# A GLU product with its weights stationary, a state turned ahead of the value product, a norm behind the first output unit, in an encoder step on eight cores

## The chip, the cores and the metric
The kernel runs on one Trainium2 chip, on all 8 of its cores. Every core owns 80 tokens and reads all weights: it computes keys, values and S5 inputs of all 512 prompt tokens and of its stream (528 rows), and everything else for its 80 tokens. The metric is the device time of the slowest core, in microseconds (us). Engines: PE is TensorE, DVE VectorE, ACT ScalarE, POOL GpSimd, SP SyncE, whose queue loads the weights.

## The reference, cut
One layer: a combined input projection feeds an mLSTM (4 heads, matrix memory c) and an S5 group (complex diagonal states); their outputs meet in one output projection, and an FFN follows.

```python
proj = h @ p['w_in']                          # q, k, v, output gate, input gate, forget gate, u
num = jnp.einsum('bhts,bhsv->bthv', s, v) + jnp.einsum('bht,bhvd,bthd->bthv', g_inter, c0, q)
h   = num / scale                             # scale from the normaliser: the last column of the products
c_new = decay[..., None, None] * c0 + jnp.einsum('bhs,bshv,bshd->bhvd', ws, v, k)
...
hn = hs * lax.rsqrt(jnp.mean(hs * hs, axis=-1, keepdims=True) + EPS) * g_mh
out_a = (hn * jax.nn.sigmoid(og)).reshape(bt, seqlen, D_A)
z = jax.nn.gelu(ys)                           # ys: output of the S5 scan
gate = jax.nn.sigmoid(z @ p['w_glu'] + p['b_glu'])
out_b = z * gate
mix = jnp.concatenate([out_a, out_b], axis=-1) @ p['w_out']
```
D_MODEL is 2048, w_glu 1024 x 1024, w_out 2048 x 2048; 512 prompt tokens and 8 running streams of 16 tokens. A core owns 64 prompt tokens and the 16 of one stream (OWN = 64, DSEQ = 16, TO = 80).

## The kernel before
**Weight units.** All large weights come in units of 1 MB, 128 partitions x 2048 numbers, numbered in the order of use: 0 to 3 keys, 4 to 11 S5 inputs (U_S5), 12 to 31 v, q and output gate (U_V), 32 to 35 w_glu (U_GLU), 36 to 51 w_out (U_OUT), from 52 the FFN (U_FFN). SyncE loads unit n into a ring of raw slots (3 slots before unit 32, later 10 to 13) as soon as a semaphore frees the slot: most often unit_done, which PE raises behind each unit. Ring slots of the later part lie over memory that the first part has left, so the load of unit 41 also waits for y_done (BLOCKS).

**Splitting.** Products have to be exact to float32, so each operand is split in two float32r parts: ACT writes hi (line 1159), DVE writes lo = raw - hi (line 1559), each in two instructions of 1024 columns a unit. Three products then make one: hi by hi, hi by lo, lo by hi. hi and lo have rings of their own, freed by unit_done. Each engine executes its instructions in the order in which they are written, and what stands behind a waiting instruction waits as well.

**Order of the S5 input part.** Between the PE work of the units 6 to 12 stand side jobs by the table SIDE: "powers k" are eight transposes (line 746) of the input powers bpw of step k, which DVE computes for even k (powers_of, six operations at lines 491 to 500, out of 128 x 512 tiles) and POOL for odd k; powers_of(k) first waits until PE has done the transposes of powers k - 2. "steps k" (line 772) turns inputs with them. powers 4 stands at (10, 1), powers 5 at (10, 3). On DVE, powers_of(4) stood behind the rows of the gates (up to line 1793), lo(11) and the gates' scans (lines 1798 to 1803).

**The GLU and output stage.** PE computes y of the S5 scan (line 978), the value product of the mLSTM over the core's own tokens (line 988, 4 heads x 4 tiles of time, in PSUM banks 2 to 5), turns the keys (line 995), and then multiplies z by w_glu with row_unit (line 672): the tile of z, 128 x 80, stands as the weights, and 512 columns of w_glu move, so that the result is token-major, 80 x 512 in a bank. Behind the second GLU unit it turns c0n, the running stream's matrix memory (line 1013), which ACT loads from its queue behind the sigmoid of the output gate (line 1428: 512 KB, rows of 512 B); behind the third it adds the stream's part to the numerator (lines 1020 and 1021), for which ACT copies the turned memory to cts (line 1438). The four banks' gate is copied out (glu_row, line 1455), turned back to channel-major by eight transposes (line 1027), and passed through the sigmoid into gates (line 1462). DVE multiplies by z (ob), ACT and DVE split that into ot_hi and ot_lo. Ahead of them on DVE and ACT stands the norm of the heads (lines 1899 to 1913), whose result og PE turns behind the third output unit (line 1049). wide_unit (line 658) runs the output units and the FFN; the order of the 16 tiles in w_out is OUT_TILES, first tiles 8 to 15, those of the S5 group, which are all ready at once by ob_lo, then 0 to 7.

c0n is needed again in the FFN's first part, where the memory is decayed and the new outer product added.

Of the kernel before, what the change touches and what calls it, by code (L numbers as in the profile page):

```python
# [8 lines left out]
F32 = mybir.dt.float32  # L9
# [8 lines left out]
P = 128  # L18
# [43 lines left out]
KB = 1024  # L62
# [29 lines left out]
OUT_BANK = [0, 1, 6, 7]  # L92

# [80 lines left out]
def build(nc, a, o):  # L174
# [138 lines left out]
    c0n = at("c0n", [P, 2 * H, P], M + 48.75 * KB)  # L313
    dt = at("dt", [P, PT, H, OWN], M + 79.75 * KB)
# [11 lines left out]
    z_hi = at("z_hi", [P, 8, TO], X2 + 18.5 * KB, F32R)  # L326
    z_lo = at("z_lo", [P, 8, TO], X2 + 21 * KB, F32R)
# [6 lines left out]
    glu_row = at("glu_row", [TO, 2, 512], X2)  # L334
# [21 lines left out]
    with ExitStack() as ctx:  # L356
# [64 lines left out]
        glu_evac, glu_turned = sem("glu_evac"), sem("glu_turned")  # L421
# [103 lines left out]

        def va_tile(t, h):

            return va[h // 2][:, (t + 1) % TT if h < 2 else t, h % 2, :]
# [9 lines left out]
        s5_state = {0: a["state_s5_re"], 1: a["state_s5_im"]}  # L538
        N_SMALL = 20
# [4 lines left out]
        def _(sp):  # L544
            def load(n):
# [82 lines left out]
        def _(pe):  # L628
# [353 lines left out]

            pe.wait_ge(ones_ready, 1)
            pe.wait_ge(v_stored, 2 * TT)
# [16 lines left out]

            for n in range(U_GLU, U_OUT):
                c, j = divmod(n - U_GLU, 2)
                if n == U_GLU:
                    pe.wait_ge(z_lo_ready, 1)
                    pe.wait_ge(kw_ready, 2)
                row_unit(n, psum[0:TO, c, :], (z_hi, z_lo), slice(0, TO), 4 * j, j == 0, j == 1
                         ).then_inc(unit_done, 1)
                if n == U_GLU + 1:

                    pe.wait_ge(c0_loaded, 16)
                    for b in range(2 * H):
                        m = pe.transpose(psum[:, 6 + b // 4, P * (b % 4):P * (b % 4 + 1)], c0n[:, b, :], ident[:])
                    m.then_inc(c0_turned, 1)
                if n == U_GLU + 2:
                    pe.wait_ge(qg_ready, 1)
                    pe.wait_ge(cts_ready, 3)
                    for h in range(H):
                        out = psum[OWN:TO, 2 + h, 0:VA1]
                        pe.matmul(out, pt_s[:, h, :], va_tile(PT, h)[0:DSEQ, :], start=True, stop=False)  # L1020
                        m = pe.matmul(out, qg[:, h, :], cts[:, h, :], start=False, stop=True)
                    m.then_inc(num_done, 1)

            def turn_gate(c):
                pe.wait_ge(glu_evac, c + 1)
                for k in range(4):
                    m = pe.transpose(psum[:, c, TO * k:TO * (k + 1)], glu_row[:, c, P * k:P * (k + 1)],
                                     ident[0:TO, 0:TO])
                m.then_inc(glu_turned, 1)

            turn_gate(0)
            turn_gate(1)

            def out_bank(c):
                if c < 2:
                    pe.wait_ge(gate_ready, 4 * c + 4)

            for i, k in enumerate(OUT_TILES):
                if k == 8:
                    pe.wait_ge(ob_lo, 1)  # L1040
# [4 lines left out]
                if i == 2:  # L1045
# [93 lines left out]
        def _(act):  # L1139
# [288 lines left out]
            act.dma_start(c0n[:], a["state_mlstm_c"][0, 0].rearrange("h (v p) d -> p (h v) d", v=2)  # L1428
                          ).then_inc(c0_loaded, 16)
            act.wait_ge(z_in, 1)  # L1430
            after(act.activation(z[:], z[:], ACT.Gelu_apprx_tanh))
            act.activation(z_hi[:], z[:], ACT.Copy).then_inc(z_hi_ready, 1)
# [3 lines left out]
            act.wait_ge(c0_turned, 1)  # L1436
            for b in range(2):
                act.activation(cts[:, 2 * b:2 * b + 2, 0:DV], psum[:, 6 + b, :].rearrange("p (h v) -> p h v", h=2),
                               ACT.Copy).then_inc(cts_ready, 1)
            hi(U_GLU + 3)  # L1440
            hi(U_OUT)

# [6 lines left out]
            m.then_inc(head_sums, 1)  # L1449
            act.wait_ge(head_mean, 1)  # L1450
            act.activation(head[:, 2, :], head[:, 1, :], ACT.Sqrt).then_inc(head_root, 1)

            def glu_copy(c):
                act.wait_ge(unit_done, U_GLU + 2 * c + 2)
                act.activation(glu_row[:, c, :], psum[0:TO, c, :], ACT.Copy).then_inc(glu_evac, 1)

            glu_copy(0)
            glu_copy(1)
            for c in range(2):
                act.wait_ge(glu_turned, c + 1)  # L1460
                for b in range(4 * c, 4 * c + 4):
                    act.activation(gates[:, b, :], psum[:, c, TO * (b % 4):TO * (b % 4 + 1)], ACT.Sigmoid,
                                   bias=chan[:, b, R_BGLU:R_BGLU + 1]).then_inc(gate_ready, 1)
            for q in range(2):
                act.wait_ge(ob_ready, q + 1)
# [787 lines left out]
```

## Time and profile before

| | us |
|---|---|
| median of 3 runs | 1006.0 |
| lowest, highest | 1004.37, 1042.88 |
| the profiled execution | 1000.71 |
| span of its slowest core (core 0) | 998.9 |
| spans of the cores 0 to 7 | 998.9, 986.6, 976.5, 998.1, 976.3, 997.5, 996.0, 984.7 |
| PE busy | 873.0 (87%) |
| DVE busy | 654.9 (66%) |
| ACT busy | 507.5 (51%) |
| POOL busy | 237.6 (24%) |

All views are of core 0. The page lists, for the whole span, what each engine did and the chain of work that ended last. The chain, followed over time, names for each stretch what had to end before the next could begin. A timeline lists an engine's instructions with the idle time ahead of each in square brackets and what released it.

### The profile page before, as it was taken

How to read it: one execution, taken by the hardware profiler on the slowest of the kernel's cores; microseconds unless marked ns; L12 is line 12 of the kernel's file. 1: busy time of each engine (PE TensorE's matmuls, PEld its weight loads, DVE VectorE, ACT ScalarE, POOL GpSimd, SP SyncE). 2: the span in 40 equal slices, each digit the busy share in tenths (PEclk: the TensorE clock that was granted, in tenths of full speed). 3: DMA queues.
4: the chain of work that ended last, by engine and by line, in shares of the span. 5: the costliest groups of instructions: out<-in, count | busy, mean ns of one | idle time of the engine just before them, and what ended most of it. 6: DMA issues, size and time to landing. Idle time of an engine off the chain costs nothing.

```text
span 998.9 us, 11567 instructions; the slowest of 8 cores (976.3 to 998.9 us)
## 1 busy us (share of the span) xinstructions
PE 873.0 (87%) x4481; PEld 626.1 (63%) x4481; DVE 654.9 (66%) x857; ACT 507.5 (51%) x667; POOL 237.6 (24%) x446
## 2 busy tenths in 40 slices
PE   1599999978988997887578989998999998999986
PEld 1477999867766765665335466665666665666553
DVE  1555385463316877456456678787888887888875
ACT  1534234323223443321466566775777775768763
POOL 0000693043975979850000100000000000000001
PEclk9799999998999999798879989998999998999988
DMA  9964147631142344675927998999999999999990
GB/s 152 166 80 121 44 63 65 69 59 43 43 85 85 84 120 126 93 126 185 342 92 261 298 341 281 341 345 339 333 346 342 332 345 342 329 340 341 331 360 28
DMA packets 57329, 205.28 MB, mean 206 GB/s; under 512 B 16065, under 2 KB 17285, under 8 KB 40426
## 3 DMA queue, kind: packets, MB, share of 16 engines
q1 hardware_dynamic: 55246, 199.84, 69.5%
q0 software_dynamic: 800, 3.09, 1.1%
q10 hardware_dynamic: 1228, 1.61, 0.5%
q8 instruction: 35, 0.57, 0.2%
q14 instruction: 20, 0.16, 0.1%
HBM read 202.71 MB, written 1.82 MB: 205 GB/s over the span
## 4 chain that ended last, share of the span: by engine, by line
PE 70%; DMA 14%; DVE 9%; ACT 4%; issue 1%; SPq 0%; POOL 0%; POOLq 0%; ACTq 0%; DVEq 0%
PE psum L658 38%; PE psum L691 19%; DMA raw<-in_w_in 5%; DMA xrow<-in_x_rows 4%; PE psum L672 3%; DMA c0n<-in_state_mlstm_c 3%; DVE lo L1559 2%; DMA raw<-in_w_down 2%; PE psum L701 2%; ACT hi L1159 2%; DVE ud_lo L1691 1%; PE psum L746 1%; PE psum L737 1%; PE psum L755 1%; DVE ud_hi L1687 1%
## 5 line engine op out<-in xcount | busy, mean ns | idle before, releaser
L1559 DVE TENSOR_TENSOR lo<-raw,hi 128x1024 fp32r<-128x1024 f32 (+1 forms) x384 | 441.9, 1195 | 231.4 <-ACT hi L1159 230.8
L1159 ACT ACTIVATE hi<-raw 128x1024 fp32r<-128x1024 f32 (+1 forms) x384 | 370.9, 1017 | 203.6 <-PE psum L658 106.3
L691 PE MATMUL psum<-hi,xt_hi 128*128 128x512 f32 x320 | 137.4, 429 | 26.3 <-DVE lo L1559 17.1
L658 PE MATMUL psum<-hi,ht_hi 128*80 128x512 f32 x352 | 139.0, 395 | 3.1 <-DVE ht_lo L1991 1.7
L658 PE MATMUL psum<-hi,ht_lo 128*80 128x512 f32 x352 | 138.7, 394 | 0.0
L658 PE MATMUL psum<-lo,ht_hi 128*80 128x512 f32 x352 | 138.5, 394 | 0.0
L691 PE MATMUL psum<-hi,xt_lo 128*128 128x512 f32 x320 | 131.7, 411 | 0.0
L691 PE MATMUL psum<-lo,xt_hi 128*128 128x512 f32 x320 | 130.8, 409 | 0.0
L691 PEld LDWEIGHTS psum<-hi,xt_hi 128*128 128x128 f32 x320 | 78.6, 245 | 39.2 <-DVE lo L1559 13.1
L2204 POOL TENSOR_TENSOR xres<-xres,mix 80x512 f32<-80x512 f32 x3 | 4.2, 1405 | 394.6 <-DVE mix L2032 394.6
L691 PEld LDWEIGHTS psum<-lo,xt_hi 128*128 128x128 f32 x320 | 78.1, 244 | 9.4
L691 PEld LDWEIGHTS psum<-hi,xt_lo 128*128 128x128 f32 x320 | 78.7, 246 | 7.9
L658 PEld LDWEIGHTS psum<-hi,ht_hi 128*80 128x80 f32 x352 | 52.3, 149 | 33.5 <-ACT hid L1528 2.8
L658 PE MATMUL psum<-hi,h_hi 128*80 128x512 f32 x176 | 71.9, 409 | 0.0
L658 PE MATMUL psum<-hi,h_lo 128*80 128x512 f32 x176 | 71.6, 407 | 0.0
L658 PE MATMUL psum<-lo,h_hi 128*80 128x512 f32 x176 | 71.4, 405 | 0.0
L658 PEld LDWEIGHTS psum<-lo,ht_hi 128*80 128x80 f32 x352 | 52.4, 149 | 29.2 <-issue 0.5
L658 PEld LDWEIGHTS psum<-hi,ht_lo 128*80 128x80 f32 x352 | 52.3, 149 | 28.8 <-issue 0.4
L658 PEld LDWEIGHTS psum<-hi,h_hi 128*80 128x80 f32 x176 | 27.5, 156 | 15.2 <-issue 1.9
L658 PEld LDWEIGHTS psum<-lo,h_hi 128*80 128x80 f32 x176 | 27.2, 154 | 15.5 <-issue 2.1
L658 PEld LDWEIGHTS psum<-hi,h_lo 128*80 128x80 f32 x176 | 27.2, 155 | 15.1 <-issue 1.6
L672 PE MATMUL psum<-hi,xt_hi 128*80 128x512 f32 (+1 forms) x80 | 32.4, 404 | 4.6 <-DVE lo L1559 4.5
(393 smaller groups left out, 1133.6 us busy)
## 6 DMA issues: line engine op xcount, KB each, us to landing
raw<-in_w_down SPq DMA_DIRECT2D x44, 1024.0 KB, 23.3
raw<-in_w_in SPq DMA_DIRECT2D x32, 1024.0 KB, 9.6
raw<-in_w_gate SPq DMA_DIRECT2D x32, 1024.0 KB, 13.8
raw<-in_w_up SPq DMA_DIRECT2D x32, 1024.0 KB, 16.5
raw<-in_w_out SPq DMA_DIRECT2D x16, 1024.0 KB, 9.0
raw<-in_w_gate SPq DMA_DIRECT2D x16, 768.0 KB, 17.5
raw<-in_w_up SPq DMA_DIRECT2D x16, 768.0 KB, 18.1
xrow<-in_x_rows SPq DMA_DIRECT2D x4, 1024.0 KB, 32.0
```

The lines of the kernel that those rows point to most:

```text
L658: m = pe.matmul(psum[0:TO, banks[c], :], row_tiles[rp][:, tile, :], w[wp][:, 512 * c:512 * (c + 1)], start=(first and wp == 0 and rp == 0) ...
L672: m = pe.matmul(out, rows[rp][:, k0 + k, cols], w[wp][:, 512 * k:512 * (k + 1)], start=(first and k == 0 and wp == 0 and rp == 0), stop=(l ...
L691: m = pe.matmul(psum[:, V_BANK[t], :], rows(rp, 4 * j + k, t), w[wp][:, 512 * k:512 * (k + 1)], start=(j == 0 and k == 0 and wp == 0 and r ...
L701: m = pe.matmul(psum[0:3 * DSEQ, V_BANK[PT], :], xs[:, 2 * j + k // 2, first:first + 3 * DSEQ], w[wp][:, 512 * k:512 * (k + 1)], start=(j ...
L737: m = pe.matmul(psum[:, OWN_BANK[h], 0:HALF], gate_parts[:, GP * k:GP * k + P], xt[rp][:, k, HALF * h:HALF * (h + 1)], start=(k == 0 and r ...
L746: m = pe.transpose(psum[:, r, P * q:P * (q + 1)], bpw[k % 2][:, r, q, :], ident[:])
L755: m = pe.matmul(psum[64 * b:64 * b + 64, 1, STEPS * g:STEPS * (g + 1)], u_row[i // 4][:, first:first + GI, :].rearrange("p i q -> p (i q)" ...
L1159: act.activation(hi_of(n)[:, half], raw_of(n)[:, half], ACT.Copy).then_inc(hi_ready, 1)
L1559: dve.tensor_tensor(lo_of(n)[:, half], raw_of(n)[:, half], hi_of(n)[:, half].bitcast(F32), ALU.subtract).then_inc(lo_ready, 1)
L1687: dve.tensor_copy(ud_hi[k % 2][rows, q, :], u_own[rows, k, :]).then_inc(ud_hi_ready, 1)
L1691: m = dve.tensor_tensor(ud_lo[k % 2][rows, q, :], u_own[rows, k, :], ud_hi[k % 2][rows, q, :].bitcast(F32), ALU.subtract)
L2204: pool.tensor_tensor(xres[:, 512 * c:512 * (c + 1)], xres[:, 512 * c:512 * (c + 1)], mix[:, 512 * c:512 * (c + 1)], ALU.add).then_inc(y_re ...
```

## The change
Four things are changed.

- powers_of(4) on DVE is written ahead of lo(11) and the scans, where it stood behind them.
- The memory of the running stream is loaded twice. POOL loads it into a new tile, c0_first, in its second own-token step of the scan; PE turns it right behind y, into banks 2 and 3, ahead of the value product, whose heads now run in the order 2, 3, 0, 1, since heads 0 and 1 want the banks that ACT has yet to copy to cts. POOL loads c0n itself behind that turn, and DVE waits for it (c0_loaded, 32) before the decay. The load of unit 41 on SP waits for the turn as well.
- The GLU product has the weights stationary: a tile of w_glu, 128 x 128, against zz, which holds z_hi and z_lo side by side (160 columns) for the hi part of the weights, and z_hi alone (80 columns) for their lo part. The result is channel-major, in eight places of four banks (GLU_PLACE), its two halves are summed by an ACT copy and a DVE addition, and the eight transposes and glu_row fall away. The gate of tiles 8 to 11 can be finished while the second half of w_glu runs; ob_lo counts the two halves. The stream's part of the numerator now stands behind all four GLU units.
- The norm of the heads stands on ACT and DVE behind the gate's work and the first three output units' splits, and PE turns og behind the fifth output unit (i == 4) instead of the third.

The core of the diff:

```diff
@@ DVE, gates
             after(dve.tensor_tensor(li, li, x, ALU.add))
+            powers_of(4)
             lo(11)
...
-            powers_of(4)
             lo(12)
@@ SP, load of unit 41
                         sp.wait_ge(y_done, BLOCKS)
+                        sp.wait_ge(c0_turned, 1)
@@ PE, behind y
+            pe.wait_ge(v_stored, 2 * TT)
+            pe.wait_ge(c0_loaded, 16)
+            for b in range(2 * H):
+                m = pe.transpose(psum[:, 2 + b // 4, P * (b % 4):P * (b % 4 + 1)], c0_first[:, b, :], ident[:])
+            m.then_inc(c0_turned, 1)
...
-            for h in range(H):
+            for h in (2, 3, 0, 1):
+                if h == 0:
+                    pe.wait_ge(cts_ready, 3)
@@ PE, GLU
+            pe.wait_ge(z_lo_ready, 1)
+            pe.wait_ge(kw_ready, 2)
             for n in range(U_GLU, U_OUT):
                 c, j = divmod(n - U_GLU, 2)
-                row_unit(n, psum[0:TO, c, :], (z_hi, z_lo), slice(0, TO), 4 * j, j == 0, j == 1
-                         ).then_inc(unit_done, 1)
-                if n == U_GLU + 1:
-                    pe.wait_ge(c0_loaded, 16)
...
+                w = parts_of(n)
+                pe.wait_ge(lo_ready, 2 * n + 2)
+                for b in range(4 * c, 4 * c + 4):
+                    bank, first = GLU_PLACE[b]
+                    for k in range(4):
+                        tile_cols = slice(512 * k + P * (b % 4), 512 * k + P * (b % 4 + 1))
+                        pe.matmul(psum[:, bank, first:first + 2 * TO], w[0][:, tile_cols],
+                                  zz[:, 4 * j + k, :, :].rearrange("p r t -> p (r t)"),
+                                  start=(j == 0 and k == 0 and first == 0), stop=False)
+                        m = pe.matmul(psum[:, bank, first:first + TO], w[1][:, tile_cols], zz[:, 4 * j + k, 0, :],
+                                      start=False, stop=(j == 1 and k == 3 and b % 4 >= 2))
+                m.then_inc(unit_done, 1)
...
-            turn_gate(0)
-            turn_gate(1)
@@ PE, output units
-                if k == 8:
-                    pe.wait_ge(ob_lo, 1)
+                if k in (8, 12):
+                    pe.wait_ge(ob_lo, k // 4 - 1)
...
-                if i == 2:
+                if i == 4:
@@ ACT
+            act.wait_ge(c0_turned, 1)
+            for b in range(2):
+                act.activation(cts[:, 2 * b:2 * b + 2, 0:DV], psum[:, 2 + b, :].rearrange("p (h v) -> p h v", h=2),
+                               ACT.Copy).then_inc(cts_ready, 1)
             act.wait_ge(y_done, BLOCKS)
...
             hi(U_GLU + 3)
+            glu_copy(0)
             hi(U_OUT)
+            gate_part(0)
+            ob_copy(0)
+            glu_copy(1)
+            hi(U_OUT + 1)
+            gate_part(1)
+            hi(U_OUT + 2)
+            ob_copy(1)
@@ DVE
+            gate_sums(0)
+            lo(U_OUT)
+            gate_product(0)
+            gated_lo(0)
+            gate_sums(1)
+            lo(U_OUT + 1)
+            gate_product(1)
+            lo(U_OUT + 2)
+            gated_lo(1)
@@ DVE, decay of the memory
             dve.wait_ge(cs_done, 1)
+            dve.wait_ge(c0_loaded, 32)
@@ POOL, own-token steps
+                if t == 1:
+                    pool.wait_ge(own_dve, 1)
+                    pool.dma_start(c0_first[:], c0_rows).then_inc(c0_loaded, 16)
...
+            pool.wait_ge(c0_turned, 1)
+            pool.dma_start(c0n[:], c0_rows).then_inc(c0_loaded, 16)
             pool.wait_ge(unit_done, U_GLU)
```

How the instructions stand before and after, by engine. First VectorE around lo(11) (rows are the gates' rows, bpw the input powers, lo_2 the low part of unit 11). Before:

```order
L1793 TENSOR_TENSOR rows_173<-rows_173,rows_175 4x528
L1559 TENSOR_TENSOR lo_2_79<-raw_2_76,hi_1_81 128x1024 x2
L1798 SCALAR_TENSOR_TENSOR rows_177<-rows_174,ident 4x512
L1799 SCALAR_TENSOR_TENSOR rows_176<-rows_174,rows_173 4x512
L1798 SCALAR_TENSOR_TENSOR rows_177<-rows_174,ident 4x16
L1799 SCALAR_TENSOR_TENSOR rows_176<-rows_174,m0s,rows_173 4x16
L1801 TENSOR_TENSOR rows_175<-rows_177,rows_176 4x528
L1802 TENSOR_TENSOR rows_174<-rows_173,rows_177 4x528
L1803 TENSOR_SCALAR rows_173<-rows_175,m0s 4x16
L491 TENSOR_TENSOR bpw_156<-lbp,bbar 128x4x64 x2
L491 TENSOR_TENSOR btmp_160<-lbp,bbar 128x4x64 x2
L497 TENSOR_TENSOR bpw_156<-bpw_156,btmp_160 128x512
```

After:

```order
L1811 TENSOR_TENSOR rows_173<-rows_173,rows_175 4x528
L492 TENSOR_TENSOR bpw_156<-lbp,bbar 128x4x64 x2
L492 TENSOR_TENSOR btmp_160<-lbp,bbar 128x4x64 x2
L498 TENSOR_TENSOR bpw_156<-bpw_156,btmp_160 128x512
L492 TENSOR_TENSOR bpw_156<-lbp,bbar 128x4x64 x2
L492 TENSOR_TENSOR btmp_160<-lbp,bbar 128x4x64 x2
L501 TENSOR_TENSOR bpw_156<-bpw_156,btmp_160 128x512
L1577 TENSOR_TENSOR lo_2_79<-raw_2_76,hi_1_81 128x1024 x2
L1817 SCALAR_TENSOR_TENSOR rows_177<-rows_174,ident 4x512
L1818 SCALAR_TENSOR_TENSOR rows_176<-rows_174,rows_173 4x512
L1817 SCALAR_TENSOR_TENSOR rows_177<-rows_174,ident 4x16
L1818 SCALAR_TENSOR_TENSOR rows_176<-rows_174,m0s,rows_173 4x16
```

The six powers operations moved from behind the scans to a place ahead of lo_2; nothing else moved.

Second, TensorE from the end of y to the start of the GLU (cdiag: y; va and dt: value product; kk: keys). Before:

```order
L978 MATMUL psum<-su_b,cdiag 32x80 x10
L988 MATMUL psum<-va_127,dt 64x257 x8
L988 MATMUL psum<-va_128,dt 64x257 x8
L995 MATMUL psum<-ident,kk 128x128 x8
L672 MATMUL psum<-hi_0_108,z_hi 80x512
L672 MATMUL psum<-hi_0_108,z_lo 80x512
L672 MATMUL psum<-lo_0_95,z_hi 80x512
```

After:

```order
L985 MATMUL psum<-su_b,cdiag 32x80 x10
L993 MATMUL psum<-ident,c_first 128x128 x8
L1003 MATMUL psum<-va_128,dt 64x257 x8
L1003 MATMUL psum<-va_127,dt 64x257 x8
L1010 MATMUL psum<-ident,kk 128x128 x8
L1027 MATMUL psum<-zz,hi_0_108 128x160
L1030 MATMUL psum<-zz,lo_0_95 128x80
L1027 MATMUL psum<-zz,hi_0_108 128x160
```

The turn of c_first stands behind y, the value product begins with the heads of va_128, and the GLU's weights are tiles of hi and lo with z (zz) moving.

Third, ScalarE from y on (og: output gate, cts: the turned memory, u_own: the gate). Before:

```order
L1426 ACT_TABLE_LOAD
L1426 ACTIVATE og<-psum 80x512 x2
L1428 DMA c0n<-in_state_mlstm_c 128x8x128
L1431 ACT_TABLE_LOAD
L1431 ACTIVATE z<-z 128x640
L1432 ACTIVATE z_hi<-z 128x640
L1159 ACTIVATE hi_0_108<-raw_0_82 128x1024 x2
L1159 ACTIVATE hi_1_109<-raw_1_83 128x1024 x2
L1159 ACTIVATE hi_2_110<-raw_2_84 128x1024 x2
L1438 ACTIVATE cts<-psum 128x2x256 x2
L1159 ACTIVATE hi_0_108<-raw_3_85 128x1024 x2
L1159 ACTIVATE hi_1_109<-raw_4_86 128x1024 x2
```

After:

```order
L1434 ACTIVATE cts<-psum 128x2x256 x2
L1438 ACT_TABLE_LOAD
L1438 ACTIVATE og<-psum 80x512 x2
L1441 ACT_TABLE_LOAD
L1441 ACTIVATE z<-z 128x640
L1442 ACTIVATE zz<-z 128x8x80
L1167 ACTIVATE hi_0_108<-raw_0_82 128x1024 x2
L1167 ACTIVATE hi_1_109<-raw_1_83 128x1024 x2
L1167 ACTIVATE hi_2_110<-raw_2_84 128x1024 x2
L1167 ACTIVATE hi_0_108<-raw_3_85 128x1024 x2
L1458 ACTIVATE u_own<-psum 128x240
L1458 ACTIVATE u_own<-psum 128x80
L1167 ACTIVATE hi_1_109<-raw_4_86 128x1024 x2
```

The copy to cts moved from behind the third hi of the GLU to the front, ahead of both table loads, and the DMA left ACT's queue.

## Rows read from the trace of the kernel before
**Rows 1.** The page, part 4: the chain that ended last, by engine

```profile
PE 70%; DMA 14%; DVE 9%; ACT 4%; issue 1%; SPq 0%; POOL 0%; POOLq 0%; ACTq 0%; DVEq 0%
```

**Rows 2.** TensorE's timeline: start, us, engine, line, operation, xcount [idle before]

```profile
202.56 1.03 PE L746 MATMUL psum<-ident,bpw 128*128 128x128 f32 x8
...
218.21 0.39 PE L691 MATMUL psum<-lo,xt_hi 128*128 128x512 f32 x1
228.56 1.94 PE L746 MATMUL psum<-ident,bpw 128*128 128x128 f32 x8 [9.96 <-DVE bpw L500]
```

**Rows 3.** The chain of waits: start us, us, what

```profile
230.50 4.60 PE psum L691 x12
...
236.18 3.15 PE psum L691 x12
```

**Rows 4.** VectorE's timeline, around lo(11) and powers 4

```profile
213.53 3.73 DVE L1559 TENSOR_TENSOR lo<-raw,hi 128x1024 fp32r<-128x1024 f32 x2 [7.80 <-ACT hi L1159]
...
224.09 0.74 DVE L491 TENSOR_TENSOR bpw<-lbp,bbar 128x256 f32<-128x256 f32 x2
...
227.72 0.69 DVE L500 TENSOR_TENSOR bpw<-bpw,btmp 128x512 f32<-128x512 f32 x1
```

**Rows 5.** GpSimd's timeline: the end of powers 5, and of the own-token steps

```profile
221.46 1.82 POOL L500 TENSOR_TENSOR bpw<-bpw,btmp 128x512 f32<-128x512 f32 x1
...
441.44 0.19 POOL L2172 COPY fin<-su_b 128x12 f32<-128x12 f32 x1
```

**Rows 6.** The chain of waits, from y to the tenth output unit and on

```profile
470.13 3.95 PE psum L978 x128
...
474.24 25.77 DMA c0n<-in_state_mlstm_c
...
500.05 1.97 PE psum L1013 x8
...
514.20 1.65 DVE og L1913 x4
515.85 2.27 DVE lo L1559 x2
...
520.41 10.34 PE psum L658 x36
...
535.17 18.19 PE psum L658 x72
...
555.70 8.51 PE psum L658 x36
```

**Rows 7.** TensorE's timeline: value product, keys, start of the GLU, numerator

```profile
473.96 7.15 PE L988 MATMUL psum<-va,dt 128*64 128x257 f32 x32
481.05 1.09 PE L995 MATMUL psum<-ident,kk 128*128 128x128 f32 x8
483.98 0.43 PE L672 MATMUL psum<-hi,z_hi 128*80 128x512 f32 x1 [1.84 <-issue]
...
505.69 0.60 PE L1020 MATMUL psum<-va,pt_s 16*16 16x257 f32 x2
...
509.43 0.61 PE L1021 MATMUL psum<-cts,qg 128*16 128x257 f32 x2
```

**Rows 8.** ScalarE's timeline behind y

```profile
474.15 1.28 ACT L1426 ACT_TABLE_LOAD   x1 [13.79 <-PE psum L978]
...
478.60 0.74 ACT L1432 ACTIVATE z_hi<-z 128x640 fp32r<-128x640 f32 x1
```

**Rows 9.** The chain of waits: gate inputs, scores, a load in the FFN

```profile
103.39 8.00 PE psum L737 x64
...
425.10 1.73 PE psum L832 x16
...
924.10 22.99 DMA raw<-in_w_down
```

**Rows 10.** Windows: us; busy of PE, PEld, DVE, ACT, POOL; clock; DMA share; GB/s

```profile
500.00:540.00 40.00, 30.47 (x123) 18.01 (x124) 21.91 (x39) 24.94 (x48) 0.00 (x0) 0.82 0.42 158
```

More of the change, by code:

```diff
@@ L1015, in _ @@
[L1015 to L1029, printed above, removed]
@@ L1034, in out_bank @@
+                m.then_inc(unit_done, 1)
+            pe.wait_ge(qg_ready, 1)
+            pe.wait_ge(cts_ready, 3)
+            for h in range(H):
+                out = psum[OWN:TO, 2 + h, 0:VA1]
+                pe.matmul(out, pt_s[:, h, :], va_tile(PT, h)[0:DSEQ, :], start=True, stop=False)
+                m = pe.matmul(out, qg[:, h, :], cts[:, h, :], start=False, stop=True)
+            m.then_inc(num_done, 1)
             def out_bank(c):
-                if c < 2:
-                    pe.wait_ge(gate_ready, 4 * c + 4)
+                pe.wait_ge(glu_evac, c % 2 + 1)
@@ L1427, in _, with gate_part, ob_copy, glu_copy @@
                                ACT.Sigmoid).then_inc(og_ready, 1)
-            act.dma_start(c0n[:], a["state_mlstm_c"][0, 0].rearrange("h (v p) d -> p (h v) d", v=2)
-                          ).then_inc(c0_loaded, 16)
             act.wait_ge(z_in, 1)
             after(act.activation(z[:], z[:], ACT.Gelu_apprx_tanh))
-            act.activation(z_hi[:], z[:], ACT.Copy).then_inc(z_hi_ready, 1)
+            act.activation(zz[:, :, 0, :], z[:], ACT.Copy).then_inc(z_hi_ready, 1)
+            def gate_part(c):
+                act.wait_ge(glu_evac, c + 1)
+                for b in range(4 * c, 4 * c + 4):
+                    act.activation(gates[:, b, :], gates[:, b, :], ACT.Sigmoid,
+                                   bias=chan[:, b, R_BGLU:R_BGLU + 1]).then_inc(gate_ready, 1)
+            def ob_copy(q):
+                act.wait_ge(ob_ready, q + 1)
+                act.activation(ot_hi[:, 8 + 4 * q:12 + 4 * q, :], ob[:, 4 * q:4 * q + 4, :],
+                               ACT.Copy).then_inc(ob_hi, 1)
+            def glu_copy(c):
+                act.wait_ge(unit_done, U_GLU + 2 * c + 2)
+                for first, n, bank in glu_parts(c):
+                    v = psum[:, bank, 0:2 * TO * n].rearrange("p (k r t) -> p k r t", k=n, r=2)
+                    m = act.activation(gates[:, first:first + n, :], v[:, :, 1, :], ACT.Copy)
+                m.then_inc(glu_copied, 1)
             hi(U_GLU)
@@ L1449, in _ @@
             m.then_inc(head_sums, 1)
+            hi(U_OUT + 3)
             act.wait_ge(head_mean, 1)
             act.activation(head[:, 2, :], head[:, 1, :], ACT.Sqrt).then_inc(head_root, 1)
[L1453 to L1465, printed above, removed]
-                act.activation(ot_hi[:, 8 + 4 * q:12 + 4 * q, :], ob[:, 4 * q:4 * q + 4, :],
-                               ACT.Copy).then_inc(ob_hi, 1)
-            hi(U_OUT + 1)
-            hi(U_OUT + 2)
+            hi(U_OUT + 4)
+            hi(U_OUT + 5)
+            hi(U_OUT + 6)
             for q in range(2):
@@ L1475, in _ @@
                 m.then_inc(oat_hi, 1)
-            for n in range(U_OUT + 1, U_FFN):
+            for n in range(U_OUT + 5, U_FFN):
                 if n == U_OUT + 12:
@@ L1892, in _, with gate_sums, gate_product, gated_lo @@
                 lo(n)
+            def gate_sums(c):
+                dve.wait_ge(glu_copied, c + 1)
+                for first, n, bank in glu_parts(c):
+                    v = psum[:, bank, 0:2 * TO * n].rearrange("p (k r t) -> p k r t", k=n, r=2)
+                    m = dve.tensor_tensor(gates[:, first:first + n, :], gates[:, first:first + n, :], v[:, :, 0, :],
+                                          ALU.add)
+                m.then_inc(glu_evac, 1)
+            def gate_product(q):
+                dve.wait_ge(gate_ready, 4 * q + 4)
+                half = slice(4 * q, 4 * q + 4)
+                dve.tensor_tensor(ob[:, half, :], z[:, half, :], gates[:, half, :], ALU.mult).then_inc(ob_ready, 1)
+            def gated_lo(q):
+                dve.wait_ge(ob_ready, q + 1)
+                dve.wait_ge(ob_hi, q + 1)
+                tiles = slice(8 + 4 * q, 12 + 4 * q)
+                dve.tensor_tensor(ot_lo[:, tiles, :], ob[:, 4 * q:4 * q + 4, :], ot_hi[:, tiles, :].bitcast(F32),
+                                  ALU.subtract).then_inc(ob_lo, 1)
+            gate_sums(0)
[7 more added lines that the diff above has]
+            gated_lo(1)
             f, mean = head[:, 3, :], head[:, 1, :]
@@ L1934, in _ @@
                 m.then_inc(oat_lo, 1)
-            lo(U_OUT + 3)
             weigh_keys(2, 2)
             weigh_keys(3, 3)
-            for n in range(U_OUT + 4, U_OUT + 9):
+            for n in range(U_OUT + 7, U_OUT + 9):
                 lo(n)
```

37 lines of the change are left out of this document (11 added, 26 removed).

## The prediction, made before the changed kernel ran

> **What bounds the kernel now.** I read the page first: the chain that ended last is TensorE for 70% of the span, and DMA for 14% [rows 1]. TensorE works through weight units of 1 MB in a fixed order, so what shortens the span is an idle stretch of TensorE or slower work on it, as long as the weights keep up. Then the timelines around the two edited places, and the chain across them. The first place is a wait of 9.96 us before the input powers of step 4, released by VectorE [rows 2]. The second is the GLU stage: the chain jumps from the y products to a DMA of 25.77 us, the running streams' matrix memory c0n, and comes back to TensorE at 500.05 [rows 6]; the output units begin at 520.41 [rows 6]. A stretch that starts after a wait also runs slowly at first: eight transposes that take 1.03 us elsewhere take 1.94 us behind the first wait [rows 2], and the twelve products after them 4.60 us where the next twelve take 3.15 [rows 3]. Those slow stretches go with the waits.
>
> **Part A, powers of step 4 ahead of lo(11).** TensorE's last product before the wait starts at 218.21, and the transposes start at 228.56 [rows 2]. What it waits for are six VectorE operations from 224.09 to 228.4, about 4.3 us [rows 4], which stand behind lo(11) at 213.53 and the gate scans [rows 4]. Ahead of lo(11) VectorE was idle for 7.80 us, from 205.73, waiting for ScalarE's hi [rows 4]. The moved operations need the transposes of powers 2, which TensorE starts at 202.56 and ends by 203.6 [rows 2]. So they run from 205.7 to 210.1, in the hole, 3.4 us before lo(11) could start. I cost them at nothing; without the hole they would delay lo(11) and the scans by 4.3 us. TensorE then goes on at 218.6. Next late could be powers 5, on GpSimd: its last operation ends at 223.3 [rows 5]. TensorE wants it after the transposes (1.0), a unit (2.9), the input steps (1.1) and another unit (2.9), at about 226.5, so 3 us are left. Later loads are issued on a finished unit, and move along. The gain is the wait 10.0, the transposes 1.94 − 1.03 = 0.9, and the products 4.60 − 3.15 = 1.5: **12.4 us**.
>
> **Part B, the stream state.** c0_first is issued by GpSimd in its second own-token step, long before y, and turned right after y. GpSimd ends its steps at 441.6 [rows 5] and the y products begin at 470.13 [rows 6], so the issue (I estimate 1 us, as for any queue entry of its kind) is covered by 28 us. The load may share the DMA engines with one weight load there: 0 to 2 us, taken as 0. The second load, into c0n, comes after the turn, on GpSimd's queue; VectorE wants it only in the decay of the memory, behind the output units, and GpSimd's small load behind it (n_old) is wanted late too. SyncE's thirteenth early ring slot waits for the turn also, and every later weight load is queued behind it; this costs 2 us of a queue that then has time (below). VectorE and ScalarE lose their waits for the turn.
>
> TensorE: y ends at 474.1 [rows 6]. The eight transposes take 1.97 us at the slow rate of their row [rows 6] (to 476.1), the value product 7.1 and the keys 1.1 [rows 7]: 484.3. ScalarE sets the start of the GLU: before, it began the sigmoid at 474.15 and z_hi at 478.60 [rows 8], and TensorE the GLU at 483.98, last waiting 1.84 us [rows 7]. Now the two copies of the turned state (1.1 us, after 476.1) stand ahead, so its chain is 3.0 us late, and the GLU starts at 487.1.
>
> **Part C, the GLU product.** 4 units of 32 instructions: 64 products with 160 moving columns, 64 with 80, all with a 128x128 tile of weights. No row shows a product of this number format with so few columns. From below: 64 gate-input products of 264 columns take 8.00 us, 0.125 each, and 16 products of another format, with 128x128 weights and 64 columns, 1.73 us, 0.108 each [rows 9]. The first is the price of 264 columns, the second one of loading 128 columns of weights, as 64 columns cost no less than this. From above: the value product, 32 instructions of 257 columns in 7.1 us [rows 7], two to a product, is 0.444 per product, 1.73 ns for a column. At that rate 160 and 80 columns cost 0.277 and 0.138, 0.415 a pair. So 128 instructions cost 128 × 0.108 = 13.8 us, or 64 × 0.415 = 26.6 us. I take 13.8, as the inputs' format is that of the 0.125 row, whose rate is 0.47 ns a column. The GLU ends at 500.9.
>
> The Trainium skill ("TensorE: Matmul & The Clock Gate", section "Back-to-back issue gap") puts a stream of weight load and product at 128 columns at about 81 ns each. By it, 128 instructions are an estimated 10.4 us, and the whole change would be worth 3.4 us more; no row here shows so short a spacing with a full tile, and I stay with 0.108.
>
> The stream numerator follows: before it ran from 505.69 to 509.97, 4.3 us [rows 7]. The gate's copy, sums, sigmoid, product and splits run behind it and under the second half of the GLU; by the durations that they had they end by about 501 for the first half. The eight transposes of the gate (1 us) and their copies are gone. The output units start at 505.3 instead of 520.41 [rows 6]: **15.1 us**.
>
> **Part D, the norm behind the first output units.** From 520.41 the chain shows 36 products in 10.34 us, a wait until 535.17, and 72 products in 18.19 us: 33.0 us for nine units, to 553.4 [rows 6]. At the undisturbed rate of 8.51 us for 36 [rows 6] nine units take 25.5. The heads' norm stood in front of them: from the numerator's end, 510.0, to 515.85, 5.8 us, and one unit's lo behind it took 2.27 [rows 6, 7]. Now it begins at 505.3, with up to two units of lo in front of and inside it: 505.3 + 5.8 + 2 × 2.3 = 515.7, while TensorE asks only behind five units, at 505.3 + 14.2 = 519.5. With 0.9 for the eight transposes and about 2 for waits on lo of units 40 and 41, which now queue behind the norm, nine units take 28.4. **4.5 us**.
>
> **Does the weight supply follow?** At 924.10 the chain holds a weight load of 22.99 us [rows 9], so by then the ring's lead is used up and the FFN's weights set the pace. A gain ahead of it counts only if DMA had idle time there. Between 500 and 540 the DMA share is 0.42, so 23.2 us idle [rows 10], more than parts B to D take (19.6). They pass.
>
> **Sum.** 12.4 + 15.1 + 4.5 = 32.0. The profiled execution took 1000.71 us by the table, so it would take 968.7. Its time is 5.3 us under the median of the runs shown, 1006.0; the lowest of those is 1004.4. I set the forecast against the mean of these three, 1003.7: 1003.7 − 32.0 = **972 us**.
>
> **The rivals.** *R1, narrow products are slow.* The GLU costs 26.6 us, by the rate of the value product, or 27.6, by the weight rate at half clock: the transposes took 1.97 us after a wait, and this stage has a wait of 3 us before the GLU. For it speaks that no product of this format has under 264 columns in the trace; against it, that the format's rate is level at 0.125 for 264. It costs 12.8 us: 984.5. The Trainium skill (same page, "A second HAM failure mode: psum-queue depth-cycling") describes small pauses between groups that send the clock up and down; that is the half-clock form of this rival, and the waits above are of that kind.
> *R2, the weights don't follow.* If the DMA idle time can't be used, since the ring's slots come free too late, parts B to D shrink by some 12 us, to 984. Against it stands the 0.42.
> *R3, part A is swallowed.* Powers 5 on GpSimd, with 3 us of slack, or the loads of the next input units take over the wait; at worst all 12.4 are gone: 984. Against it: TensorE's order and the loads' triggers move together.
> *R4, the other side: slower.* One mechanism: the narrow products run at the slow rate and at half clock, 0.83 a pair, 53 us for the stage. That is 39 more than I take, 1011. It decides from (13.8 + 32.0) / 64 = 0.72 us a pair. Against it: long stretches of products recover the full clock here within a unit [rows 3].
>
> **Numbers.** Forecast 0.56, R1 0.26, R2 0.06, R3 0.09, R4 0.03. A measurement here tells 2% apart, 20 us: faster means under 984 to 986. R1, R2 and R3 lie on that line and are halved: faster 0.77, same 0.20, slower 0.03. The forecast's own range is 963 to 980. Its low end has the products at the column rate alone, 64 × (160 + 80) × 0.47 ns = 7.2 us [rows 9], 6.6 less, and none of the 2 us of waits in Part D. Its high end has 2 us of load conflict, a lost lead of 3 us at powers 5, and 3 us of waits in the gate's chain. The range for all reaches over R1 to R3, to 988, and leaves out R4 and mixtures.
>
> **What would show it.** Part A: the wait before the transposes of powers 4 is gone, and unit 10 ends 12 us earlier. Part B: no DMA in the chain between y and the output units, the transposes next to y. Part C: the 128 products take 13 to 15 us; at 26 it is R1, and the granted clock of the stretch tells which form. Part D: no wait over 1 us in the first five output units. Supply: the chain's last DMA piece is not longer than 23 us. The forecast is wrong if the GLU takes over 20 us, or if the gap of part A comes back within the next units.

## The result, and the profile after

| | before | after |
|---|---|---|
| median, us | 1024.22 (4 runs) | 990.7 (4 runs) |
| lowest, highest | 1004.37, 1042.88 | 989.79, 991.85 |
| profiled execution | 1000.71 | 991.85 |

The ratio after to before is 0.9843, 95% interval 0.9808 to 0.9879. Two of the four runs of before (1042.45 and 1042.88) fell into a disturbed state of the chip and are left out of it; the medians of the table are not comparable for that reason. Against the 1003.7 that the prediction started from, the kernel became 13.0 us faster, not 32; by the ratio it is 15.8 us of 1003.7, with an interval of 12 to 19. 990.7 lies above the forecast's own range, 963 to 980, and above the wider one, to 988.

The page of the changed kernel, its first line and its part 4:

```profile
span 990.0 us, 11724 instructions; the slowest of 8 cores (969.4 to 990.0 us)
...
PE 69%; DMA 10%; DVE 7%; SPq 7%; ACT 4%; issue 2%; POOL 0%; POOLq 0%; ACTq 0%; DVEq 0%
```

The 7% of SPq stand in the first 60 us of the span, ahead of every place that was edited. The slowest core is now core 6. The spans of the cores, from the view of all cores (span, and mean granted clock of TensorE):

```profile
core 0: 971.4 us, clock 0.946
core 1: 983.1 us, clock 0.939
core 2: 985.0 us, clock 0.943
core 3: 970.5 us, clock 0.942
core 4: 988.8 us, clock 0.941
core 5: 969.4 us, clock 0.947
core 6: 990.0 us, clock 0.934
core 7: 972.7 us, clock 0.943
```

Four cores lie near 971 and four between 983 and 990, so the stages are compared on the slowest core of each kernel. The table is worked out from the timelines of each profiled execution: the start of ScalarE's hi of unit 12, the start of the first y product, of the first output product, and the end of the 108th output product, which ends nine output units.

| slowest core of | to hi of unit 12 | to y | to the output units | nine output units | rest of the span |
|---|---|---|---|---|---|
| before (core 0) | 243.1 | 227.0 | 50.3 | 33.0 | 445.5 |
| after (core 6) | 232.5 | 231.5 | 50.4 | 28.5 | 447.1 |

Parts A and D are there, 10.6 and 4.5 us (part A is 11.6 in the mean of the eight cores, as hi of unit 12 starts at 229.5 to 232.5, where it started at 241.2 to 243.2). The stage between them, for which the prediction wrote 15.1 us less, has not moved at all.

**Part A.** VectorE's timeline of the changed kernel, around lo(11), and the chain of waits over the place where the 9.96 us of [rows 2] stood (start us, us, what):

```profile
207.88 0.76 DVE L492 TENSOR_TENSOR bpw<-lbp,bbar 128x256 f32<-128x256 f32 x2
...
211.54 0.69 DVE L501 TENSOR_TENSOR bpw<-bpw,btmp 128x512 f32<-128x512 f32 x1
215.58 3.80 DVE L1577 TENSOR_TENSOR lo<-raw,hi 128x1024 fp32r<-128x1024 f32 x2 [3.35 <-ACT hi L1167]
```

```profile
217.57 3.15 PE psum L698 x12
220.72 0.87 PE psum L753 x8
221.60 2.95 PE psum L698 x12
...
263.32 10.69 DMA raw<-in_w_in
```

The six powers operations run from 207.88 to 212.2, in the idle time ahead of lo(11), of which 3.35 us are left; the transposes (L753) follow the input steps at 220.72, and at full speed, 0.87 against the 1.94 of [rows 2]. The last line belongs to the pairs of cores, below.

**From y to the output units.** The chain of the changed kernel, answering to [rows 6]:

```profile
464.00 3.99 PE psum L985 x128
467.99 1.04 PE psum L993 x8
...
513.46 0.97 PE psum L1040 x2
514.43 15.90 PE psum L665 x60
530.33 0.56 PE psum L1057 x8
...
531.77 11.08 PE psum L665 x48
```

No DMA is left in it, the turn of the state follows y directly and takes 1.04 us, and there is no wait between the first five output units (60 products in 15.90 us), the turn of og and the next four. What fills the 50 us instead stands in TensorE's timeline (in square brackets the idle time ahead), which answers to [rows 7]:

```profile
476.02 1.09 PE L1010 MATMUL psum<-ident,kk 128*128 128x128 f32 x8
480.04 0.31 PE L1027 MATMUL psum<-zz,hi 128*128 128x160 f32 x1 [2.92 <-DVE kw L1904]
480.19 0.24 PE L1030 MATMUL psum<-zz,lo 128*128 128x80 f32 x1
480.26 0.32 PE L1027 MATMUL psum<-zz,hi 128*128 128x160 f32 x1
...
480.86 0.24 PE L1030 MATMUL psum<-zz,lo 128*128 128x80 f32 x1
480.93 0.45 PE L1027 MATMUL psum<-zz,hi 128*128 128x160 f32 x1
481.17 0.35 PE L1030 MATMUL psum<-zz,lo 128*128 128x80 f32 x1
481.33 0.48 PE L1027 MATMUL psum<-zz,hi 128*128 128x160 f32 x1
481.61 0.35 PE L1030 MATMUL psum<-zz,lo 128*128 128x80 f32 x1
481.75 0.48 PE L1027 MATMUL psum<-zz,hi 128*128 128x160 f32 x1
```

and in the windows of the GLU and of the numerator (length, busy time of PE, PEld, DVE, ACT, POOL, granted clock, DMA share, GB/s):

```profile
480.00:481.00 1.00, 0.96 (x9) 0.99 (x9) 1.00 (x2) 1.00 (x2) 0.00 (x0) 0.98 1.00 418
481.00:507.00 26.00, 26.00 (x123) 25.68 (x122) 9.74 (x12) 7.61 (x14) 0.00 (x0) 0.50 0.51 182
507.00:514.40 7.40, 7.40 (x17) 0.93 (x15) 6.08 (x8) 5.38 (x11) 0.00 (x0) 0.50 0.28 101
514.40:518.50 4.10, 4.10 (x11) 2.51 (x11) 1.13 (x7) 1.88 (x8) 0.00 (x0) 0.50 0.87 334
518.50:525.00 6.50, 6.50 (x29) 4.18 (x29) 4.38 (x9) 5.53 (x7) 0.00 (x0) 1.00 0.62 178
```

For four pairs of products the start of one pair and the next lie 0.22 us apart. From 480.93 on it is 0.43 us, and the granted clock is 0.50, the lower of TensorE's two levels, 1.2 GHz. TensorE is busy for all of the 26.0 us that follow, and the clock does not come back; the numerator, 4.3 us before, then takes 7.7 (506.7 to 514.4) at the same level. The clock is back 4.1 us into the output units, whose products move 512 columns: it was at the lower level for 37.5 us in all, without a gap in TensorE's work.

### The profile page after: what moved, and what is told of

Read it like the earlier page. It is cut to its first block, busy times and chain, and to the rows that moved or that the text cites. A ratio compares the mean times of both kernels' runs of the same rounds, so it can differ in the third digit from the quotient of the medians.

```text
span 990.0 us, 11724 instructions; the slowest of 8 cores (969.4 to 990.0 us)
## 1 busy us (share of the span) xinstructions
PE 888.4 (90%) x4553; PEld 642.5 (65%) x4553; DVE 655.2 (66%) x862; ACT 506.3 (51%) x668; POOL 237.7 (24%) x448
## 4 chain that ended last, share of the span: by engine, by line
PE 69%; DMA 10%; DVE 7%; SPq 7%; ACT 4%; issue 2%; POOL 0%; POOLq 0%; ACTq 0%; DVEq 0%
PE psum L665 39%; PE psum L698 16%; DMA raw<-in_w_in 8%; SPq L579 5%; PE psum L679 3%; DMA raw<-in_w_down 2%; DVE lo L1577 2%; ACT hi L1167 2%; PE psum L1027 2%; PE psum L708 2%; PE psum L1030 1%; SPq L582 1%; PE psum L744 1%; PE psum L762 1%; PE psum L795 1%
## 5 line engine op out<-in xcount | busy, mean ns | idle before, releaser
L665 PEld LDWEIGHTS psum<-lo,h_hi 128*80 128x80 f32 x176 | 26.7, 152 | 15.2 <-issue 1.2
```

What stands on the lines that cost most here:

```text
L665: m = pe.matmul(psum[0:TO, banks[c], :], row_tiles[rp][:, tile, :], w[wp][:, 512 * c:512 * (c + 1)], start=(first and wp == 0 and rp == 0) ...
```

## The experiments

Theory 1: the narrow products themselves bring the clock down. Theory 2: the wait ahead of the GLU brings it down. The first four kernels separate them, and part A from the rest.

**Part A alone.**

```diff
             after(dve.tensor_tensor(li, li, x, ALU.add))
+            powers_of(4)
             lo(11)
...
-            powers_of(4)
             lo(12)
```

> The kernel before, with the powers of step 4 ahead of lo(11) and nothing else. Theory (part A holds in full): ScalarE's hi of unit 12 starts near 230.5 on every core instead of 241 to 243, the stretches behind it keep their lengths (hi of unit 12 to y 216 to 232, y to the output units 40 to 51), and the time is 12 us less than before, ratio 0.988. Rival (swallowed): hi of unit 12 is early, but hi of unit 12 to y grows by 8 to 12 us on every core, and the ratio is 0.995 or more.

Measured: ratio 0.9881 (0.9859 to 0.9904). The hi of unit 12 starts between 230.0 and 232.6 on all cores (before 241.2 to 243.2), hi of unit 12 to y takes 217 to 233. Part A is worth 12 us on the chip on which the kernel before took 1006 to 1010, and hi of unit 12 to y does not take it back.

**The old form of the GLU product in the changed kernel.**

```diff
-                        pe.matmul(psum[:, bank, first:first + 2 * TO], w[0][:, tile_cols],
-                                  zz[:, 4 * j + k, :, :].rearrange("p r t -> p (r t)"),
...
+                row_unit(n, psum[0:TO, c, :], (zz[:, :, 0, :], zz[:, :, 1, :]), slice(0, TO), 4 * j, j == 0, j == 1
+                         ).then_inc(unit_done, 1)
+                if n == U_GLU + 2:
+                    turn_gate(0)
...
+            turn_gate(1)
```

> The changed kernel with the GLU product in its old form: z as the weights, 512 columns of w_glu moving, eight transposes of the gate; numerator between the last GLU unit and the second turn. Theory 1 (the narrow products themselves bring the clock down): here it stays at full speed, the four units take 11.1 us plus 0.5 for a turn, the numerator 4.3, y to the output units is 33 us instead of 50.4, and the time is about 974. Theory 2 (the 6.4 us wait before y and the 2.9 us wait before the GLU bring it down, whatever is multiplied): the four units take about 20 us at half clock, the numerator 7.7, y to output units 45, time about 986.

Measured: ratio 0.9673 (0.9645 to 0.9700), y to the output units 32.7 to 34.0 us. That is the time that theory 1 gave, but not its reason: on seven of eight cores units and turn took 13.2 us, on one 11.7. The clock did fall, to 0.52 in the windows of core 2, and was at 1.00 again some 4 us after the start of the GLU. So the clock falls behind the wait here too, on seven cores, and with products of 512 columns it comes back; on core 3, behind the same wait of 2.92 us, it stayed at 1.00. There units and turn took 11.7 us, less than the 14.5 that the narrow products take at full clock (below); but the nine output units then took 29.3 us, 2.0 more than they do behind narrow products at full clock.

**256 moving columns.** All GLU products move 256 columns; the columns beyond zz are not used.

```diff
-GLU_PLACE = [(0, 0), (0, 160), (0, 320), (6, 0), (1, 0), (1, 160), (1, 320), (7, 0)]
+GLU_PLACE = [(0, 0), (0, 256), (6, 0), (6, 256), (1, 0), (1, 256), (7, 0), (7, 256)]
...
+                            m = pe.matmul(psum[:, bank, first:first + 256], w[wp][:, tile_cols],
+                                          zz_all[:, at_k:at_k + 256], start=(wp == 0 and j == 0 and k == 0 and first == 0),
```

> The changed kernel with 256 columns moving in each GLU product instead of 160 and 80 (the extra columns are not used). Theory 1a (the price per column doubles and the clock falls only for narrow products): 0.12 us an instruction, 128 of them 15 to 16 us, granted clock 1.0, y to the output units 37 us, time near 977. Theory 1b (weights changed with each product set rate and clock, whatever the width): 256 columns cost 0.24 at full clock, over 30 us, and the time is 995 or more. Theory 2 (the waits bring the clock down): 0.21 to 0.24 each at half clock, about 28 us, no better than the changed kernel.

Measured: ratio 0.9711 (0.9672 to 0.9750), the GLU 16.7 us on seven cores and 15.2 on one, y to the output units 36.0 to 37.4. Two lines of core 0's timeline, at full clock:

```profile
493.96 0.28 PE L1030 MATMUL psum<-zz_all,lo 128*128 128x256 f32 x1
494.07 0.28 PE L1030 MATMUL psum<-zz_all,hi 128*128 128x256 f32 x1
```

0.117 us from start to start for 256 columns. In the changed kernel at full clock a pair of 160 and 80 columns takes 0.22, 0.11 a product: 96 and 176 columns more cost next to nothing. Theory 1a gave the time, but neither its doubled price of a column, against which the weight loads of the next kernel speak, nor its clock of 1.00: the clock fell on seven cores and came back 4.1 to 4.8 us after the start, as in the row form. At the lower level its products start 0.213 us apart, as far as those of the changed kernel, half of whose 0.43 a pair this is.

**The wait filled.** The value product of head 1 is computed twice more between the keys and the GLU.

```diff
+            for again in range(2):
+                for t in range(PT):
+                    pe.matmul(psum[0:OWN, 3, 0:VA1], dt[:, t, 1, :], va_tile(t, 1), start=(t == 0), stop=(t == PT - 1))
             pe.wait_ge(z_lo_ready, 1)
```

> The changed kernel with the value product of one head computed twice more between the keys and the GLU, which fills TensorE's 2.9 us wait (3.6 us of work; the result is the same). Theory 1 (the narrow products bring the clock down): the clock falls again within the first ten products, the GLU takes 26 us, the time is that of the changed kernel or 1 us more. Theory 2 (the wait brings it down): the GLU runs at full clock, 0.222 a pair, 14.2 us, the numerator 4.3, and the time is about 976.

Measured: ratio 0.9687 (0.9652 to 0.9722), 14.5 us for the GLU on every core, y to the output units 35.1 to 35.9. Timeline and window of core 0:

```profile
476.02 3.68 PE L1019 MATMUL psum<-va,dt 128*64 128x257 f32 x16
479.63 0.34 PE L1030 MATMUL psum<-zz,hi 128*128 128x160 f32 x1
479.81 0.24 PE L1033 MATMUL psum<-zz,lo 128*128 128x80 f32 x1
479.88 0.32 PE L1030 MATMUL psum<-zz,hi 128*128 128x160 f32 x1
```

```profile
479.60:494.10 14.50, 14.50 (x130) 14.42 (x130) 10.12 (x12) 7.73 (x13) 0.00 (x0) 1.00 0.82 299
```

The narrow products, unchanged, run through 14.5 us at granted clock 1.00. So they don't bring the clock down. What they cost at full clock is shown by the weight loads of the same core (PEld):

```profile
481.86 0.19 PEld L1030 LDWEIGHTS psum<-zz,hi 128*128 128x128 f32 x1
481.97 0.19 PEld L1033 LDWEIGHTS psum<-zz,lo 128*128 128x128 f32 x1
482.08 0.19 PEld L1030 LDWEIGHTS psum<-zz,hi 128*128 128x128 f32 x1
482.19 0.19 PEld L1033 LDWEIGHTS psum<-zz,lo 128*128 128x128 f32 x1
```

They start every 0.11 us (0.112 in the mean of 60), ahead of a product of 160 columns as ahead of one of 80. A narrow product costs its weight load, whatever it moves. It is not a price that every product has: the 128 products of y, with 32 columns of weights and 80 moving, take 3.99 us, 0.031 each.

Theory 1 falls as it was put; theory 2 holds for the fall, and the row form and the 256 columns show the other half: which products come after it decides whether the clock returns. The next four kernels were made for that, and for part B.

**A shorter wait.** The keys are turned between the heads of the value product, and weighed on VectorE ahead of the split of z.

```diff
             for h in (2, 3, 0, 1):
                 if h == 0:
+                    pe.wait_ge(og_ready, 2)
+                    turn_keys(0, 7)
+                    turn_keys(1, 0)
                     pe.wait_ge(cts_ready, 3)
...
+            weigh_keys(0, 7)
+            weigh_keys(1, 0)
             dve.wait_ge(z_hi_ready, 1)
```

> The changed kernel with the keys turned in the middle of the value product (behind heads 2 and 3) and weighed on VectorE ahead of the split of z; nothing is added or left out. The wait before the GLU should be 1.6 us instead of 2.9. Theory (the length of that wait decides whether the clock falls): it stays at full speed, the GLU takes 14.5 us, y to the output units is 34 us, the time near 975. Rival (any wait in this place, with narrow products behind it, is enough): the GLU takes 26 us again, y to the output units 49, the time 989.

Measured: ratio 0.9816 (0.9788 to 0.9845), y to the output units 48.1 to 48.2: the rival. The first GLU product, and windows of the slowest core:

```profile
477.17 0.31 PE L1027 MATMUL psum<-zz,hi 128*128 128x160 f32 x1 [1.54 <-DVE lo L1577]
```

```profile
477.20:479.20 2.00, 2.00 (x18) 2.00 (x18) 2.00 (x2) 2.00 (x3) 0.00 (x0) 0.96 1.03 426
479.20:502.90 23.70, 23.70 (x113) 23.62 (x113) 8.63 (x11) 7.43 (x13) 0.00 (x0) 0.50 0.60 210
```

1.54 us of wait suffice, on all eight cores. The clock falls 2 us after the products begin, and stays at the lower level for 23.7 us of uninterrupted work. The ratio can't be told from that of the changed kernel, 0.9843: the intervals overlap.

**The same order with the row form.** The edit of the kernel above on that of the row form.

> The kernel with the GLU product in its old form (512 columns moving, early state, powers moved, norm moved), with the keys turned early as well. Theory: the wait before the GLU is 1.6 us, no dip of the clock, GLU units and one turn 11.7 us, y to the output units 31.5 us on every core, the time near 973, the best so far. Rival: the dip of 1.5 us stays and the time is that of the old form without this change, about 975.

Measured: ratio 0.9651 (0.9627 to 0.9675, 5 runs), the lowest of all. The row form wants only the first half of lo for its first products, so its wait is 0.4 us, and the clock stays up. GLU and turn take 11.6 us, y to the output units 29.7 to 30.4. Window and chain of its slowest core:

```profile
470.00:490.00 20.00, 19.58 (x91) 11.60 (x89) 14.54 (x15) 18.70 (x25) 0.40 (x1) 1.00 1.00 360
```

```profile
477.38 8.57 PE psum L680 x36
```

The 36 products of the first three GLU units take 8.57 us. It is ahead of the row form without the edit by 0.2%, less than either interval.

**Part B alone,** in the kernel before: c0_first loaded by GpSimd, turned behind y, c0n loaded behind the turn, GLU and norm as they were.

```diff
+                    pool.dma_start(c0_first[:], c0_rows).then_inc(c0_loaded, 16)
...
-            act.dma_start(c0n[:], a["state_mlstm_c"][0, 0].rearrange("h (v p) d -> p (h v) d", v=2)
-                          ).then_inc(c0_loaded, 16)
```

> The kernel before with the stream state loaded and turned early, and nothing else changed. Theory (part B is worth the wait for c0n, on the cores that have it): y to the output units falls from 50 to 40 us on the cores that had 50, and stays at 40 on the two that had 40, since their load had landed; the time is 10 us less than before, ratio 0.990. Rival (the load is only moved in among other loads, which pay for it): hi of unit 12 to y grows by several us and the ratio is 0.997 or more.

Measured: ratio 0.9924 (0.9895 to 0.9952), y to the output units 39.7 to 41.2 on all cores. Six of the eight cores had 49.5 to 50.9, two had 40: the wait is gone where it was, about 10 us. The ratio is worth 7.7 us of 1009 (4.8 to 10.6), so that some of it may be lost elsewhere; where was not shown.

**One wide unit first.** 256 columns in unit 32 alone, 160 and 80 in the other three, the wait of 2.9 us left.

```diff
+                            width = 256 if n == U_GLU else TO * (2 - wp)
```

> The changed kernel with 256 columns moving in the first GLU unit alone, 160 and 80 in the other three; the wait of 2.9 us ahead of them is left. Theory (wide products lift the clock, narrow ones hold it but do not lift it): it falls in the first unit, comes back within it or at the start of the second, and the whole GLU takes 16 to 17 us, y to the output units 37. Rival (narrow products behind a dip always run slowly): the first unit takes 5.5 us, the others 6.6 each, the GLU 25 us.

Measured: ratio 0.9687 (0.9651 to 0.9722), the GLU 16.2 us on every core, y to the output units 36.2 to 36.9. Windows of its slowest core, from the first product on:

```profile
480.30:482.30 2.00, 2.00 (x12) 2.00 (x13) 2.00 (x2) 1.03 (x2) 0.00 (x0) 0.69 1.02 426
482.30:484.50 2.20, 2.20 (x13) 2.20 (x12) 2.20 (x3) 0.00 (x0) 0.00 (x0) 0.51 1.02 413
484.50:496.50 12.00, 12.00 (x108) 11.95 (x108) 6.48 (x9) 7.27 (x12) 0.00 (x0) 1.00 0.74 246
```

The clock falls in the wide unit and returns in it, 4.2 us after its start (the unit takes 5.4); the three narrow units then hold it for 12 us. In these kernels the clock came back under wide products, and narrow ones only kept it.

## Why the prediction was wrong

- **Part A, 12.4 us: right.** Alone it gives 0.9881, 12 us of 1009. Its six operations ended 3.35 us before lo(11), where the prediction had 3.4.
- **Part B: right in mechanism.** The turn takes 1.04 us rather than the 1.97 of the slow rate, the GLU starts 16.0 us after the first y product where the sum had 17.0, and the wait for c0n is gone; alone that is worth 10 us of the stage on the cores that had it, and 7.7 us of the time.
- **Part C is the step that failed:** "So 128 instructions cost 128 × 0.108 = 13.8 us", and with it the numerator "before it ran from 505.69 to 509.97, 4.3 us". The price at full clock was right in its reason, the weight load: 0.112 us each where it took 0.108, and 14.5 us in all. What failed is the clock. The prediction itself had TensorE wait 2.8 us ahead of the GLU (484.3 to 487.1) and priced what follows at full clock. On core 0 the row form had started at full clock behind 1.84 us [rows 7]; but in the same execution the clock fell behind that wait on cores 2 and 5, and came back 3.8 us after the start of the GLU (core 2's window stands below). Measured were 26.6 and 7.7 us, 12.8 + 3.4 = 16.2 more, which takes all of the 15.1 us and about 1 us that part B had over. The argument that long stretches of products recover the clock within a unit [rows 3] was drawn from products with 512 columns and doesn't hold for narrow ones.
- **R1 was the case that came,** in its half-clock form (27.6 us foreseen, 26.6 measured), but its time, 984.5, left the numerator at 4.3 us. The size agrees for the reason that it gave, the weight load at half clock: 0.213 us each, twice 0.108 being 0.216. Its other form, the rate of the value product, did not come: a pair costs 0.22 us at full clock, half of the 0.415.
- **Part D, 4.5 us: the mechanism is right, its exact size luck.** The waits of about 2 us on lo that it allowed for did not come; instead the output units ran their first 4.1 us at the lower clock. With the filled wait, where they start at full clock, the nine units take 27.3 us and part D is worth 5.7.
- **Weight supply:** the rest of the span grew from 445.5 to 447.1 us, and to 447.9 to 449.9 on the slowest cores of the faster kernels. The chain's last DMA piece is 24.32 us long in the changed kernel and 27.58 with the filled wait, longer than the 23 that the prediction set as a sign. So 2 to 4 us of what is saved ahead of it may be given back there, a small part of R2, which the prediction counted as all or nothing. It is not shown: the kernel with part A alone has 449.2 us and a last piece of 25.42 as well, and the kernels of the experiments ran in later sessions on two chips, where the kernel before took 1006 to 1013 us in most of its runs and was not traced.
- **The sum.** With its wait filled, the changed kernel gives 0.9687, 31.4 us of 1003.7 (28 to 35), against the 32.0 predicted. With the wait, 32.0 − 16.2 leaves 15.8, and by the ratio 15.8 came (12 to 19); that they agree to a tenth is chance. The two profiled executions lie only 8.9 us apart: there the stretch before y took 231.5 us against 227.0, and the rest of the span 1.6 more. The first of these depends on the pairs, below, and differs from run to run.

The window of core 2 in the kernel before, whose first GLU product starts at 474.89 behind a wait of 1.76 us (columns as in the windows above, the granted clock is the 0.50):

```profile
475.30:478.70 3.40, 3.40 (x10) 2.00 (x9) 3.40 (x4) 0.63 (x1) 0.00 (x0) 0.50 0.98 315
```

The Trainium skill ("TensorE: Matmul & The Clock Gate", section "A second HAM failure mode: psum-queue depth-cycling") describes a clock that goes up and down with small pauses between groups. With the narrow products of this case it went down once, behind a single pause of 1.5 or 2.9 us, and stayed down without a pause. The 81 ns that the Trainium skill gives for 128 moving columns with a weight load each (same page, section "Back-to-back issue gap"), and the 10.4 us that the prediction estimated from them, are not reached: a weight load and product took 112 ns at full clock, and the 128 of them 14.5 us.

## What to carry to other kernels

Price a stretch behind a wait at the lower clock, unless products with many moving columns come first, and let everything that follows it without such products, here the numerator, bear that price too. Here a product cost at least its weight load, so where the weights change with each, few moving columns save nothing. Of two forms of a product, the one with few moving columns can cost little more at full clock and twice that in place. Fill the wait, put one wide unit first, or keep the wide form (to shorten the wait to 1.5 us got nothing back for the narrow form): by their ratios (0.9687, 0.9687 and 0.9673 against 0.9843) these got back 16, 16 and 17 us here, and a wide form with a short wait 19 (0.9651).

## What the runs showed of the hardware that was not expected

- Products of this format whose 128x128 weights change each time cost 0.112 us with 160 and with 80 moving columns and 0.117 with 256, at full clock; at the lower one 0.213 with 80, 160 and 256.
- In a stretch without a gap the granted clock can stay at 0.50 for 37.5 us (narrow products, then the numerator, then 4.1 us of output units), while it was back 3.4 to 4.9 us after the start of the GLU with 256 and 512 columns. Which property of the narrow products keeps it there, their columns or the share of time in which they move, stays open.
- A wait does not always bring it down. Behind 2.9 us it fell on all eight cores of the changed kernel and of the one with a wide unit first, on seven of eight with the row form and with 256 columns everywhere, and on five of eight with part B alone; behind 1.8 us with the row form, on two of eight before and three of eight with part A alone; behind 1.54 us with narrow products, on all eight; behind 0.4 us, on none. What decides it was not tried.
- **One core of each pair falls behind.** In all ten profiled executions, one of the cores 0 and 1, one of 2 and 3, of 4 and 5, and of 6 and 7 takes 7.5 to 15.5 us longer from hi of unit 12 to y than the other; which one differs between executions. The first place is the load of unit 15. In the kernel before it lands in 12.4, 12.6, 13.2 and 14.0 us on the cores 0, 3, 5 and 6, and in 5.8, 5.9, 6.5 and 7.2 on the others. The chain shows it, before on core 0:

```profile
273.89 12.44 DMA raw<-in_w_in
```

and after, as the last line of part A's chain above, 10.69 us on core 6. In all ten executions the slowest core, which sets the time, is one that fell behind. That the two cores of a pair load the same weights at the same moment and one is served after the other is what this looks like; it was not tried by an experiment.
